# Convolution taps split sixteen to fifteen between TensorE and VectorE, and a layer norm from running sums of squares

### What does this kernel compute?

```python
def layer_norm(x, g, b):
    mu = jnp.mean(xf, axis=-1, keepdims=True)
    var = jnp.mean(jnp.square(xf - mu), axis=-1, keepdims=True)
    y = (xf - mu) * lax.rsqrt(var + NORM_EPS)
    return (y * g + b)

def conv_module(h, w_pw1, w_dw, b_dw, ln_g, ln_b, w_pw2):
    u = h @ w_pw1
    a, gate = jnp.split(u, 2, axis=-1)
    u = a * jax.nn.sigmoid(gate)
    u = lax.conv_general_dilated(u, w_dw ...) + b_dw   # 31 taps, each channel by itself
    u = jax.nn.silu(layer_norm(u, ln_g, ln_b))
    return u @ w_pw2

def sq_relu_mlp(h, w1, w2):
    return jnp.square(jax.nn.relu(h @ w1)) @ w2
...
        ol = conv_module(hl, *cargs); oc = conv_module(hc, *cargs)
        xl = xl + mod_l[2] * ol;      xc = xc + mod_c[2] * oc
        hl = modulate(rms_norm(xl, norm2_g[i]), mod_l[3], mod_l[4])
        xl = xl + mod_l[5] * sq_relu_mlp(hl, w_ff1[i], w_ff2[i])
```

### What was edited?

Tiles 0 to 5 have four blocks of four taps on TensorE where they had three (`TAP_BLOCKS`), so VectorE has 15 taps instead of 19; VectorE also makes the low parts of the first projection's weights, and ScalarE writes the tap matrices, both of which GpSimd did. The layer norm's squares are of the tiles before the mean is subtracted, are added up tile by tile on GpSimd, and the variance is the mean square less the square of the mean. `shifted` of the last tile has its own buffer. Modulation chunks 20 and 21 move behind the norm's spreading. In `head`, the clamping of each product at zero comes ahead of the squares; in the split norm ScalarE squares two late pieces, not all, ahead of the early root. The core of the diff:

```diff
-TAP_BLOCKS = (3, 3, 3, 3, 3, 3, 4, 6)
-GATE_AT = (16, 10, 10, 10, 10, 10, 10)
-SUMS_AT = (18, 15, 15, 15, 15, 15, 13, 6)
+TAP_BLOCKS = (4, 4, 4, 4, 4, 4, 4, 6)
+GATE_AT = (12, 8, 8, 8, 8, 8, 8)
+SUMS_AT = (14, 13, 13, 13, 13, 13, 13, 6)
...
-    def sum_over_channels(e, src):
-        for t in range(KT):
-            e.eng.wait_ge(S["ln_sq_ready"], t + 1)
-            for b in range(TOK // P):
-                ins = e.eng.matmul(acc[0][:, 0:6], src[:, t, b * P:b * P + P], to_token_column(b),
-                                   start=t == 0 and b == 0, stop=t == KT - 1 and b == 5)
-        ins.then_inc(S["stat_ready"], 1)
+    def sum_over_channels(e, src, dst):
+        for b in range(TOK // P):
+            ins = e.eng.matmul(dst, src[:, b * P:b * P + P], to_token_column(b), start=b == 0, stop=b == 5)
+        return ins
...
# split norm, ScalarE
-        for i in range(FIRST_SPLIT[n]):
+        ahead = min(2, FIRST_SPLIT[n])
+        for i in range(ahead):
             square_late(i)
         e.eng.wait_ge(S["root_in_early"], early + 1)
         e.eng.activation(token_stat[:, c0 // P:c1 // P], token_stat[:, c0 // P:c1 // P], ACT.Sqrt
                          ).then_inc(S["root_out_early"], 1)
+        for i in range(ahead, FIRST_SPLIT[n]):
+            square_late(i)
...
# SyncE: the last tile's shifted rows
-            if i:
+            if 0 < i < KT - 1:
                 sp.wait_ge(S["conv_summed"], i)
...
# ScalarE, in the loop over tiles
+                place_taps(i + 1)
                 take_taps(i + 1)
+                if i:
+                    square_tile(i - 1)
...
# GpSimd
         for i in range(1, KT - 1):
-            split_first(e, split_low)
-            split_first(e, split_low)
-            if i < KT - 1:
-                place_taps(i + 1)
             add_tile(i - 1)
+            if i > 1:
+                add_square_tile(i - 1)
         add_tile(KT - 2)
+        add_square_tile(KT - 2)
+        pool.wait_ge(S["mean_begun"], 1)
+        add_tile(KT - 1)
+        add_square_tile(KT - 1)
...
# VectorE: taps, then the layer norm
+                if i < KT - 2 and t - GATE_AT[i] in (1, 2):
+                    split_first(e, split_low)
...
-        with e.loop(KT) as i:
-            TT(tile_of(cv, i, slice(0, TOK)), tile_of(cv, i, slice(0, TOK)), token_cols(pa), ALU.subtract
-               ).then_inc(S["centred"], 1)
-        inverse_root(e, 3, FULL, 2, sums=acc[0])
+        for i in range(5):
+            centre(i)
+        mean, less = tmp[:, 0:6], tmp[:, 8:14]
+        dve.wait_ge(S["stat_ready"], 3)
+        e.step(dve.tensor_copy(mean, acc[0][:, 512:518]))
+        e.step(STT(out=less, in0=mean, scalar=-1.0, in1=mean, op0=ALU.mult, op1=ALU.mult))
+        e.step(TT(token_stat[:, 0:6], acc[0][:, 0:6], less, ALU.add))
+        e.step(TS(token_stat[:, 0:6], token_stat[:, 0:6], 0.0, EPS, ALU.max, ALU.add))
+        reciprocal_for_root(e, token_stat[:, 0:6])
+        for i in range(5, KT):
+            centre(i)
...
# VectorE: head of the feed-forward
                 for j in range(SPLIT_SLOTS):
                     values = early_cols(n, take_unit(e)) if j < 2 else after_unit(e, third_cols())
-                    square_of_relu(values, 0, j, EARLY[n][0], EARLY[n][1])
-                for j in range(SPLIT_SLOTS):
-                    square_of_relu(late_cols(n, take_unit(e)), 0, j, LATE[n][0], LATE[n][1]).then_inc(S["hid_ready"], 1)
+                    positive(values, j, EARLY[n][0], EARLY[n][1])
+                for j in range(2):
+                    positive(late_cols(n, take_unit(e)), j, LATE[n][0], LATE[n][1])
+                for j in range(2):
+                    square(j, EARLY[n][0], EARLY[n][1])
+                    square(j, LATE[n][0], LATE[n][1]).then_inc(S["hid_ready"], 1)
+                positive(late_cols(n, take_unit(e)), 2, LATE[n][0], LATE[n][1])
...
# TensorE: layer norm
-        pe.wait_ge(S["mod_copied"], 19)
-        mod_chunk(20, acc[1][:, 0:512])
-        sum_over_channels(e, sq)
+        pe.wait_ge(S["cv_added"], KT)
+        sum_over_channels(e, cv_sum, acc[0][:, 512:518])
+        pe.wait_ge(S["ln_added"], KT - 1)
+        sum_over_channels(e, sq_sum, acc[0][:, 0:6]).then_inc(S["stat_ready"], 1)
+        spread_root_of_mean(e, FULL, 2, pbk)
+        pe.wait_ge(S["centred"], KT)
         turn_mod(18, late_rows(18, 1))
-        spread_root_of_mean(e, FULL, 2)
         turn_mod(19, late_rows(19, 1))
-        turn_mod(20, late_rows(20, 1))
-        mod_chunk(21, pbk[:, 0:512])
+        mod_chunk(20, pa[:, 0:512])
+        mod_chunk(21, acc[1][:, 0:512])
+        pe.wait_ge(S["mod_copied"], 22)
```

More of the change, by code:

```diff
@@ L214, in _build @@
     qk_gain = sb("qk_gain", [P, 2])
-    third_hi = sb("third_hi", [P, D], F32R)
+    third_at = region(D * 4)
+    third_hi = sb("third_hi", [P, D], F32R, third_at)
     e_at = region(20480)
@@ L219, in _build @@
     hid_lo = [sb(f"hid_lo{b}", [P, 4, TOK], F32R, h_at + (2 + b) * 4 * TOK * 4) for b in range(2)]
-    sq = sb("sq", [P, KT, TOK], at=h_at)
     squares = [sb(f"squares{b}", [P, TOK], at=u_at + 18432 + 3072 * b) for b in range(2)]
@@ L246, in _build @@
     tap_rows = [sb(f"tap_rows{b}", [P, max(TAP_BLOCKS[b::2]), P], at=h_at + 16384 + 2048 * b) for b in range(2)]
-    shifted = sb("shifted", [P, 4, PAD + CTX + PAD + LAT + 6], at=e_at)
+    shifted = [sb(f"shifted{n}", [P, 4, PAD + CTX + PAD + LAT + 6], at=at) for n, at in enumerate((e_at, al_at + 8192))]
+    sq_sum = sb("sq_sum", [P, TOK], at=third_at)
+    sq_tile = sb("sq_tile", [P, TOK], at=e_at + 12864)
     zero_rows = sb("zero_rows", [P, D], at=u_at)
@@ L760, in late_rows @@
         at = 512 + 8 * (n - LAST_CHUNKS[0])
-        return pbk[:, at:at + 8 * count]
+        return pa[:, at:at + 8 * count]
     def to_token_column(b):
@@ L895, in spread_mean, with spread_root_of_mean @@
         spread_root_of_mean(e, segs, k_root)
-    def spread_root_of_mean(e, segs, k_root):
+    def spread_root_of_mean(e, segs, k_root, bank=pa):
         e.eng.wait_ge(S["root_out"], k_root)
         for b in range(segs[0][0] // P, TOK // P):
-            ins = e.eng.matmul(pa[:, CTX + b * P:CTX + b * P + P], token_stat[:, b:b + 1].to_broadcast([P, P]),
+            ins = e.eng.matmul(bank[:, CTX + b * P:CTX + b * P + P], token_stat[:, b:b + 1].to_broadcast([P, P]),
                                mats[:, M_ID, :], start=True, stop=True)
@@ L1098, in stack_rows @@
             for n in range(SHIFTS):
-                sp.dma_start(shifted[32 * n:32 * n + 32, :, 0:width],
+                sp.dma_start(shifted[i == KT - 1][32 * n:32 * n + 32, :, 0:width],
                              bass.AP(u_t, by_vector(i) + n, [[u_rows, 32], [32 * u_rows, 4], [1, width]])
@@ L1122, in _ @@
         mod_load(e, 22)
+        load_pw(22)
         mod_load(e, 23)
-        load_pw(22)
         load_pw(23)
@@ L1288, in take_taps, with place_taps, square_tile @@
             act.activation(taps[i % 2][:, TAPS:TAPS + 1], cols[:, bias:bias + 1], ACT.Copy).then_inc(S["taps_ready"], 1)
+        def place_taps(i):
+            if i >= 2:
+                act.wait_ge(S["conv_summed"], i - 1)
+            for j in range(TAP_BLOCKS[i]):
+                by = stacked_taps(by_vector(i) + SHIFTS * j, i)
+                for g in range(4):
+                    ins = act.activation(tap_rows[i % 2][:, j, 32 * g:32 * g + 32], mod_pick[:, :], ACT.Copy,
+                                         scale=by[:, g:g + 1])
+            ins.then_inc(S["diag_ready"], 1)
+        def square_tile(i):
+            act.wait_ge(S["cv_ready"], i + 1)
+            if i >= 2:
+                act.wait_ge(S["ln_added"], i - 1)
+            act.activation((sq_tile if i else sq_sum)[:, :], cv[:, i, :], ACT.Square).then_inc(S["ln_sq_ready"], 1)
         take_taps(0)
+        act.wait_ge(S["prepared"], 3)
+        place_taps(0)
         for i in range(KT):
@@ L1314, in _ @@
         copy_row(18, acc[1][:, 0:512])
+        square_tile(KT - 2)
         copy_row(19, acc[1][:, 512:1024])
-        with e.loop(KT) as i:
-            act.wait_ge(S["centred"], i + 1)
-            act.activation(tile_of(sq, i, slice(0, TOK)), tile_of(cv, i, slice(0, TOK)), ACT.Square
-                           ).then_inc(S["ln_sq_ready"], 1)
+        square_tile(KT - 1)
         root(e, 2, token_stat[:, 0:TOK // P])
-        act.wait_ge(S["mod_turned"], 19)
-        copy_row(20, acc[1][:, 0:512])
         for i in range(KT):
@@ L1328, in _ @@
             act.activation(ah[:, i, :], y[:, i, :], ACT.Copy).then_inc(S["ah_ready"], 1)
-        copy_row(21, pbk[:, 0:512])
+            if i == 0:
+                act.wait_ge(S["mod_turned"], 20)
+                copy_row(20, pa[:, 0:512])
+                copy_row(21, acc[1][:, 0:512])
         split_first(e, high)
-        copy_row(22, pa[:, 0:512])
+        copy_row(22, pbk[:, 0:512])
         split_first(e, high)
-        copy_row(23, pbk[:, 0:512])
+        copy_row(23, pa[:, 0:512])
         for _ in range(KT - 4 - SPLIT_SLOTS):
```

(83 more changed lines are left out.)

### Where does the old version spend its time?

One profiled execution on the slowest core, in us unless ns is written; L12 is line 12 of the kernel. 1 busy time (PEld: TensorE's weight loads), 2 busy tenths in 40 slices (PEclk: granted clock), 3 DMA queues, 4 the chain that ended last, 5 costly groups with the idle time before them and its releaser, 6 DMA issues.

```text
span 2322.3 us, 31326 instructions
## 1 busy us (share of the span) xinstructions
PE 2212.4 (95%) x11982; PEld 1864.6 (80%) x11982; DVE 1370.6 (59%) x1796; ACT 794.8 (34%) x1100; POOL 719.5 (31%) x417
## 2 busy tenths in 40 slices
PE   6999899899999999998999999999997999799997
PEld 5887588899999999784447888887886888688885
DVE  5789842745444444544663745645327551799997
ACT  3211143111111112325663211212323533677775
POOL 1133304233333334322335344444442234111111
PEclk8999979999999999999999999999998999899999
DMA  9699931622222222120002333333231134599996
GB/s 312 198 274 275 284 104 55 262 64 64 63 63 63 63 64 73 57 64 1 10 1 64 101 97 93 99 91 113 74 94 56 60 86 154 204 394 406 399 406 251
DMA packets 254616, 328.53 MB, mean 141 GB/s; under 512 B 15022, under 2 KB 200879, under 8 KB 242231
## 3 DMA queue, kind: packets, MB, share of 16 engines
q1 hardware_dynamic: 242524, 291.65, 38.2%
q0 software_dynamic: 6688, 25.69, 2.9%
q10 hardware_dynamic: 5307, 9.83, 1.1%
HBM read 299.16 MB, written 27.98 MB: 141 GB/s over the span
## 4 chain that ended last, share of the span: by engine, by line
PE 84%; DVE 8%; DMA 3%; ACT 2%; POOL 1%; issue 1%; ACTq 0%; SPq 0%; POOLq 0%; DVEq 0%
PE acc L632 47%; PE acc L3059 8%; PE pb L3077 4%; PE acc L2566 3%; PE pa L2795 2%; PE acc L2781 2%; DMA mod_raw<-in_w_mod 2%; PE pb L2808 2%; PE acc L686 2%; PE acc L668 2%; PE pb L2517 1%; PE acc L2630 1%; DVE hid_hi L1857 1%; PE pa L2456 1%; PE acc L715 1%
## 5 line engine op out<-in xcount | busy, mean ns | idle before, releaser
L571 POOL TENSOR_TENSOR wlo<-raw,whi 128x1024 fp32r<-128x1024 f32 x192 | 480.0, 2502 | 1031.7 <-ACT whi L560 1011.9
L560 ACT ACTIVATE whi<-raw 128x1024 fp32r<-128x1024 f32 x188 | 199.1, 1060 | 892.6 <-PE acc L632 830.5
L632 PE MATMUL acc<-ah,whi 128*128 128x384 f32 (+1 forms) x1256 | 393.3, 361 | 2.6 <-DVE sg L2054 2.6
L632 PE MATMUL acc<-al,whi 128*128 128x384 f32 (+1 forms) x1256 | 388.5, 357 | 0.0
L632 PE MATMUL acc<-ah,wlo 128*128 128x384 f32 (+1 forms) x1256 | 388.4, 357 | 0.0
L632 PEld LDWEIGHTS acc<-ah,whi 128*128 128x128 f32 x1256 | 230.4, 189 | 30.4 <-issue 10.6
L632 PEld LDWEIGHTS acc<-ah,wlo 128*128 128x128 f32 x1256 | 231.3, 188 | 20.1
L632 PEld LDWEIGHTS acc<-al,whi 128*128 128x128 f32 x1256 | 231.1, 188 | 20.1 <-issue 0.5
L1877 DVE SCALAR_TENSOR_TENSOR x<-acc,mod,x 128x512 f32<-128x512 f32 (+1 forms) x174 | 109.7, 658 | 232.2 <-PE acc L632 232.1
L1060 DVE TENSOR_TENSOR expert_lo<-expert_pair,expert_hi 128x1024 fp32r<-128x1024 f32 x192 | 224.4, 1219 | 14.5 <-ACT expert_hi L1055 14.5
L1055 ACT ACTIVATE expert_hi<-expert_pair 128x1024 fp32r<-128x1024 f32 x192 | 201.4, 1059 | 63.5 <-PE acc L3059 40.0
(11 more groups left out here) (495 smaller groups left out, 3672.4 us busy)
## 6 DMA issues: line engine op xcount, KB each, us to landing
raw<-in_w_ff SPq DMA_DIRECT2D x128, 512.0 KB, 3.9
mod_raw<-in_w_mod SPq DMA_DIRECT2D x80, 512.0 KB, 7.9
expert_pair<-in_expert_w_gate SPq DMA_DIRECT2D x32, 1024.0 KB, 7.8
expert_pair<-in_expert_w_up SPq DMA_DIRECT2D x32, 1024.0 KB, 7.5
expert_pair<-in_expert_w_down SPq DMA_DIRECT2D x32, 1024.0 KB, 7.2
raw<-in_w_in SPq DMA_DIRECT2D x30, 512.0 KB, 3.8
raw<-in_conv_w_pw SPq DMA_DIRECT2D x24, 512.0 KB, 12.2
expert_rows_dram<-zero_rows POOLq DMA_DIRECT2D x1, 12288.0 KB, 38.1
```

The lines of the kernel that those rows point to most:

```text
L560: e.eng.activation(whi[e.n["q"] % 2][:, :], raw[r][:, :], ACT.Copy).then_inc(S["hi_ready"], 1)
L571: e.eng.tensor_tensor(wlo[b][:, :], raw[e.n["g"] % RING][:, :], whi[b][:, :].bitcast(F32), ALU.subtract).then_inc(S["lo_ready"], 1)
L632: ins = e.eng.matmul(o, w, m, start=keys.index(key) == n, stop=len(keys) - 1 - keys[::-1].index(key) == n)
```

### How fast was the old version?

| | before |
|---|---|
| median of 3 executions | 2323.17 us (2319.16 to 2323.88) |
| the profiled execution | 2324.08 us, span 2322.3 us |
| TensorE busy | 2212.4 us (95%) |
| VectorE, ScalarE, GpSimd busy | 59%, 34%, 31% |
| TensorE's share of the chain that ended last | 84% |
| loop over the convolution's tiles | about 76 to 258 us |
| last tile's taps, and layer norm | about 258 to 319 us |
| second projection, up to the split norm | about 319 to 368 us |

### What happened to the run time?

New time over old: 0.9897, so faster.

The changed kernel took 2298.14 us (median of 4 executions, 2294.24 to 2300.23) beside 2321.76 us for the kernel before (4 executions): 23.6 us less, a ratio of 0.9897 with a 95% interval of 0.9879 to 0.9915. The profiled execution took 2297.79 us, its span is 2295.9 us, 26.4 us shorter than that of before.

The account below looks back on a forecast made before the run. The prediction took TensorE to bound the loop over the convolution's tiles. Its terms, +7.9 - 7 - 8 - 3.5 - 1.5, summed to about -12 us, or 2311 us, with a range of 2300 to 2320 us.

Parts of the forecast that it names:

- The loop over tiles: Convolution's loop over tiles: a fourth block of taps on TensorE in six tiles lengthens it by 7.9 us.
- The layer norm: Layer norm behind the convolution's loop: fewer sums over channels, less the cost of moved chunks, give back about 7 us net.
- The heads: Feed-forward's two heads: with clamping first, about 8 us of TensorE's 9.8 us wait for VectorE go.
- The early roots: Feed-forward's split norms: three squares moved behind the root give back 3 to 4 us of TensorE's 6.0 us wait.
- The clock: Feed-forward: TensorE idles less, so it may keep its clock better, for 1 or 2 us.
- the convolution module: Loop over tiles and layer norm together: 7.9 us more and about 7 us back, ending about even.
- the feed-forwards: Where the gain was expected: about 8 us from clamping, 3.5 from the roots and 1.5 from the clock.
- The losing case I named: GpSimd's additions, chunk copies and low clock consume the norm's gain, heads' wait only moves: about 2330 us; slower: chance 0.08.

### Why was the prediction wrong: right places, sizes off?

**Main cause of the outcome.** The kernel got 23.6 us faster because TensorE, which sets the end, lost work and waits in three places while the added taps cost the loop less than their own work. The largest is the layer norm: with the running sums of squares TensorE makes 24 rows of sums over channels instead of 96 there. When the 72 rows were put back into the changed kernel it took 2312.13 us instead of 2298.14, 14.0 us more. Taking VectorE's clamps in the old order cost 9.0 us, and putting the late squares ahead of the early root 3.6 us by the medians, with intervals that overlap.

**The steps that failed** are two: the loop over tiles was priced as if TensorE never waited there and the rest of the change did nothing to it (+7.9 us, measured +2.9), and the move of the zero rows' clearing and store out of the front of layer 0's head was put at nothing (3.4 us by the traces; the excerpt of the diff leaves this move out). The terms for the layer norm, the clamps and the roots came out near their sizes in sum.

**The loop over tiles, forecast at +7.9 us: mis-sized.** The forecast took TensorE as bound by its own work, since it was busy for 180.5 of 182 us. Measured from the loop's second product: 173.0 us before, 175.9 us after, +2.9 us. The price of a block of taps was right (a tile's taps took 5.26 us instead of 3.95, 1.31 us more, six times). But with half the bytes of the modulation chunks the old loop took 166.8 us: 6.2 us of the 173.0 were waiting for loads, which the busy share hid, for the modelled matmuls run into each other. With sixteen taps the work alone then comes to 166.8 + 7.9 = 174.7 us. The four other kernels that kept the sixteen taps ran this loop in 174.8 to 176.4 us, and the one with 174.8 us is the only one in which no weight load waited for a chunk (the kernel with the late squares ahead of the early root; start:end, length, then each engine's busy time, clock, share of the transfer engines, GB/s):

```profile
85.10:259.90 174.80, 174.80 (x1303) 137.13 (x1299) 127.41 (x134) 53.60 (x159) 20.75 (x11) 1.00 0.93 266
```

The 5.0 us between 7.9 and 2.9 have two parts. With twelve taps put back into the changed kernel the loop took 170.6 us, 5.3 us less: of the taps' 7.9 us only 2.6 filled time in which TensorE had waited. The other 2.4 us (173.0 and 170.6, with the same taps) came with the rest of the change in the loop, which the forecast had called off the path. What in it did that isn't shown, and loops of the same instructions differ by up to 1.6 us between the traces. The kernel with twelve taps took 2299.27 us in its one execution, so no run shows that the added taps made the whole faster or slower. The profile had told of the waiting in the waits of the weight loads, which I didn't read; of the tile that holds the loaded chunks between 73 and 262 us, before, after, and with twelve taps put back (who waited: us, times; PEld is TensorE's weight load):

```profile
  PEld pa L2456: 8.3, 8
  PE pa L2456: 1.5, 5
```

```profile
  PEld pa L2511: 1.5, 2
```

```profile
  PEld pa L2511: 4.8, 6
```

**The layer norm, forecast at -7 us: right, and a little too small.** The stage from the last mean to the second projection fell from 35.1 to 24.3 us, -10.8. The sums that are left took 1.50 + 2.22 = 3.7 us, near the forecast 4.3. The two moved chunks took 3.15 and 1.79 us, the second at a better clock than the 3 us I had taken. Of the gain, 2.0 us were given back behind it: the second projection up to the split norm took 50.6 us instead of 48.6. That leaves -8.8 us.

**The heads, forecast at -8 us for clamping first: right, and near in size.** In the kernel before, TensorE waited 7.4 us in layer 0's head for a bank that VectorE hadn't clamped, and began the product behind the wait at a low clock: the stretch had a clock of 0.67. After, that stretch is 9.6 us shorter (15.7 and 6.1) at a clock of 1.00. The old order of clamps alone brings back 5.5 us of these, and in layer 1 2.2 us by one run's trace; the whole was 9.0 us longer with it. The rest of layer 0's head I had not priced: the clearing of the zero rows and GpSimd's store also left its front. With clamps and root as before, but those moved, the head took 12.3 us, 3.4 us less; no run undid this move alone. In the kernel before, a cast of VectorE took 6.08 us there beside the store and two low parts of weights that GpSimd made, and 0.29 us without GpSimd at work. With the store moved, the low parts alone still stretched two operations, to 2.05 and 2.37 us, so the store explains about 2 us and the clearing 0.9 us.

**The early roots, forecast at -3.5 us: right in one layer, wrong in the other.** In the split norm ScalarE makes the squares of late pieces and the early columns' root; the forecast was that TensorE gets the root sooner when three of the squares follow it. Layer 0's split norm with its late products fell from 54.2 to 48.5 us; with the late squares back ahead of the root it took 53.0 us, so the root's place is worth 4.5 us, the clock among it (0.97 and 1.00). In layer 1 the two stages took 41.7 us with the squares back ahead, 43.9 us in the change: TensorE no longer waits for the root there, but 3.4 us for the last late square. That one was not moved; it waits for VectorE, whose early norm stands before the piece to be squared, with one operation of 2.23 us beside a low part of GpSimd where it took 0.57 us with the squares ahead. No run moves that low part, so how much of the 3.4 us it makes is open.

**The clock, forecast at -1.5 us: not a term of its own.** It came with each wait that went, as in the two stretches of layer 0 above (0.67 and 0.97, then 1.00), and is in their differences.

Put together, the convolution module was forecast at about +1 us and came out at +2.9 (loop) + 0.6 (last tile's taps) - 10.8 + 2.0 = -5.3; the feed-forwards were forecast at -13 and came out at -5.7 - 9.6 - 3.7 = -19.0, each some 6 us off. But with the clamps and the root's place both undone, the changed kernel took 2309.77 us, 11.6 us more: what the forecast had priced in the feed-forwards came out near its 13 us. The other 7 us of the 19.0 it had not priced: 3.4 us in layer 0's head, 1.2 us in layer 0's split norm (54.2 and 53.0) and 2.2 us in layer 1 (47.6 and 45.4); the cause of the last two isn't shown. The losing case I named, additions and copies that use up the norm's gain, did not come: the copies held the second projection for 0.8 us.

### What carries over to other kernels?

A busy share near 100% doesn't say that an engine is bound by its own work: look at what its weight loads wait for (8.3 us here, in a loop that was 99% busy) before added work is priced in full. The busy share of the transfer engines didn't tell: it was 0.93 before and after. A wait of an engine that sets the end can be worth more than its length: here 7.4 us of waiting went and the stretch was 9.6 us shorter, since the product behind the wait had begun at the lower clock (8.17 us, and 5.88 us after). When a step is made to start earlier, ask in each place where the helper is called what its followers now run into: in layer 1 the earlier norm met a low part of GpSimd, and another wait took the old one's place. When operations of two engines collide, what stands next to the wait counts as well as the wait: here the clearing and the store were worth about a third of layer 0's gain in the head, as read from the traces.

### What did the runs show of the hardware?

An operation of VectorE on only 128x6 numbers took 2.15 us in the changed kernel, while GpSimd made two low parts beside it, and ended when they did (299.65 and 299.61 us); with the sums put back, and GpSimd done by then, the same operation took 0.18 us. A cast of 128x256 took 6.08 us while GpSimd issued a store and made two low parts, and 0.29 us without GpSimd at work; with the store moved, it was the operation ahead of the cast (2.05 us) and the cast (2.37 us) that were stretched.

The Trainium skill, page "SBUF — State Buffer", section "SBUF: two separate sides", says that a VectorE operation in a two-port mode, or one with two SBUF inputs beside a GpSimd operation that reads SBUF, shares a pair of ports with GpSimd under an exclusive lock: whichever starts first has it for its whole instruction, and the other blocks. The small operation has two SBUF inputs, and its duration agrees with that. The cast's agrees as well if it ran in such a mode, which no run here shows; but its 6.08 us lasted over a store and two instructions of GpSimd, more than the one instruction that the page speaks of.

TensorE's clock over layer 0's head was 0.67 in the mean, between the levels of 1.2 and 2.4 GHz, behind a wait of 7.4 us; without that wait it was 1.00. The same 24 matmuls of a product took 8.17 us there and 5.88 us after, by the chain of waits.
